# Hybrid trunk kernel on 8 cores: retention's decayed queries made in one go, and its gated product moved from VectorE to GpSimd (first group)

## Chip, cores and metric

One Trainium2 chip, all 8 of its cores, each with its own sequences and no exchange between them. The metric is the time of one execution in device microseconds, that of the slowest core. A core has five engines with queues of their own: TensorE (PE in the rows; PEld are its weight loads), VectorE (DVE), ScalarE (ACT), GpSimd (POOL) and SyncE (SP). They wait for each other through semaphores only.

## The reference, cut to what matters

Two trunk layers. In each, a normalised input goes through one projection whose columns feed retention, a Mamba-2 state space part and an RG-LRU; their outputs are concatenated, projected and added; a gated MLP follows. The change touches retention:

```python
q, k, v = heads(q, H_RET), heads(k, H_RET), heads(v, H_RET)      # 6 heads of 64
o, rf, rb = bidir_scan(q, k, v, v, la_f, la_b, s_ret[:, 0], s_ret[:, 1])
mu = mean(o); var = mean(square(o - mu))                          # per head
o = ((o - mu) * rsqrt(var + EPS)).reshape(Bsz, T, W_RET)
y_ret = o * p['ret_norm_g'] * silu(g)
```

In the scan, a query also reads the state carried into its chunk, scaled by the decay since the chunk's start: `einsum('bhnik,bhni,bhnkv->bhniv', q, exp(cum), s_prev)`, forwards and backwards.

## The kernel before, in words

A core holds 6 segments of 256 tokens, in two groups: the first (g = 0) has 4 segments, 1024 tokens, the second (g = 1) has 2. The program runs layer 0 group 0, layer 0 group 1, layer 1 group 0, layer 1 group 1. Each engine's order of instructions is written out by hand (pe_program, act_program, dve_program, pool_program, sp_program); `tick(name, key)` signals a step and `at(name, key)` is what a wait refers to. `Marks` counts the signals of each name.

Retention of the first group is in pe_ret0, act_ret0, dve_ret and pool_ret0:

- TensorE projects v, k and q, transposes k and q (line 741) and makes the four segment states (`states`, line 760, signal pe_rkv). It projects the gate g (line 793), of which ScalarE makes SG with Silu (line 1448), between "centred" copies of the carried states (line 1429). VectorE meanwhile chains the states from segment to segment (lines 1798 to 1867, the state chain) and masks the scores of words 0 and 1 on the way.
- GpSimd makes Qs, the queries times the decay table rdec, for the forward and the backward direction: two instructions for each segment (line 2279). There are two buffers Qs, so for segments 2 and 3 it waits until TensorE's matmuls of segments 0 and 1 have read them (pe_rin of words 4 and 5).
- The heads' loop (pe_heads) has 12 words w: token half tb = w // 6, feature chunk fc = w // 2 % 3, segment s = 2 tb + w % 2. For each, TensorE makes the scores (line 684), VectorE multiplies them by the decay mask (`masked`, line 1834, 128x1024), TensorE multiplies them by the values (line 718) and adds the carried part from Sbf and Qs (line 725, signal pe_rin).
- After every second word a norm y (0 to 5) follows: ScalarE squares (line 1387), TensorE makes the variance (line 696), ScalarE takes logarithm (line 1393) and exponential (line 1395) into rstd[y % 2], and VectorE's `normed` makes y's product with the gain and that root (line 1877, signal dve_ryt), then the gated product with SG into ycT (line 1879, signal dve_ry). VectorE's order is masks of words 2 and 3, norm 0, masks of 4 and 5, norm 1, and so on to norm 5.
- The logarithm of norm y waits until rstd[y % 2] is free, that is for dve_ry of norm y - 2.

Behind the loop come the RG-LRU's convolution (TensorE line 980, ScalarE 1482, VectorE 1917), the gates (TensorE 884, ScalarE 1500), z (TensorE 876) and the state space part. Weights come in pieces into six slots; GpSimd issues each load (line 534) once the piece that last used its slot has been used by TensorE. In pool_ret0 such issues (load_free) stand between the Qs of segments 0 and 1 and those of 2 and 3, and at the end.

SBUF is laid out by hand: an Arena with marks and releases places tiles over each other. Ktok, the keys in token order (8 chunks x 384, bf16), is read last by the state matmuls. The region is used next by the RG-LRU's xc. The second group has a layout and programs of its own (act_norms and dve_ret are shared by both groups).

## Time and profile before

| | us |
|---|---|
| median of 3 runs | 1756.2 |
| lowest and highest of them | 1755.34, 1911.31 |
| the profiled execution's own time | 1754.52 |
| its span on core 0, the slowest | 1753.0 |
| spans of the other seven cores | 1736.4 to 1751.2 |
| busy on core 0: TensorE | 1412.6 (81%) |
| VectorE | 1188.3 (68%) |
| ScalarE | 971.0 (55%) |
| GpSimd | 246.3 (14%) |

The span is the time from the first to the last instruction that the profiler recorded on a core; the execution's own time includes what lies around it. Times in the rows are counted from the span's start.

### The profile page before, as it was taken

What the parts mean: (1) busy time and instruction counts of PE and PEld (TensorE: products, weight loads), DVE (VectorE), ACT (ScalarE), POOL (GpSimd) and SP (SyncE); (2) the same over time, 40 slices, a digit from 0 to 9 for tenths busy, and PEclk for the clock granted to TensorE, in tenths of its full rate; (3) what the DMA queues carried; (4) which work ended last, traced back from release to release, by engine and by line L of the source; (5) the groups of instructions that cost most, each with busy time, mean ns of one, the idle gap of its engine ahead of it and who ended that gap; (6) DMA issues with size and microseconds to landing.
All of it is one profiled execution on the core that took longest, in us unless ns stands there. A gap on an engine that the chain in (4) does not pass through costs nothing.

```text
span 1753.0 us, 31185 instructions; the slowest of 8 cores (1736.4 to 1753.0 us)
## 1 busy us (share of the span) xinstructions
PE 1412.6 (81%) x10866; PEld 958.6 (55%) x10866; DVE 1188.3 (68%) x1884; ACT 971.0 (55%) x1670; POOL 246.3 (14%) x334
## 2 busy tenths in 40 slices
PE   2487755679998989689998685577999897968987
PEld 0244443548886545348644354454888654544863
DVE  2496577748997346739958657874899834674974
ACT  4374765656555447435655676565655545654552
POOL 2431014000000200210023301400000020021000
PEclk7698976889999989799999898688999999979999
DMA  8921146893333332279753113647323244128964
GB/s 191 183 56 29 32 74 127 138 159 59 57 58 72 59 65 38 54 128 172 139 92 66 38 28 68 128 83 127 66 50 58 55 80 75 24 53 131 177 121 161
DMA packets 48378, 156.61 MB, mean 89 GB/s; under 512 B 13792, under 2 KB 21856, under 8 KB 38496
## 3 DMA queue, kind: packets, MB, share of 16 engines
q0 software_dynamic: 25344, 130.65, 43.5%
q1 hardware_dynamic: 22880, 23.96, 4.4%
q8 instruction: 90, 1.47, 0.3%
q14 instruction: 64, 0.52, 0.1%
HBM read 271.84 MB, written 13.39 MB: 163 GB/s over the span
## 4 chain that ended last, share of the span: by engine, by line
PE 33%; DVE 28%; issue 19%; ACT 10%; DMA 7%; DVEq 1%; POOL 1%; SPq 1%; ACTq 0%; POOLq 0%
PE psd L670 10%; DVE uacc L2241 10%; DMA wbuf<-wpk 5%; DVE actT L2233 5%; PE psd L1220 3%; PE psd L1253 3%; PE psd L866 3%; DVE cacc L1942 2%; PE psd L823 2%; ACT Sbf L1429 1%; ACT Wd L1624 1%; DVE uacc L2243 1%; DVEq L108 1%; PE psd L876 1%; DMA xT<-xT 1%
## 5 line engine op out<-in xcount | busy, mean ns | idle before, releaser
L1253 PE MATMUL psd<-h2T,wbuf 128*128 128x258 bf16 x4224 | 478.1, 274 | 8.9 <-DVE h2T L1902 8.4
L1253 PEld LDWEIGHTS psd<-h2T,wbuf 128*128 128x128 bf16 x4224 | 408.7, 98 | 78.6 <-issue 18.1
L670 PE MATMUL psd<-actT,wbuf 128*128 128x512 bf16 x1056 | 244.6, 391 | 23.9 <-DVE uacc L2243 19.6
L534 POOL DMA_DIRECT2D wbuf<-wpk x156 | 83.9, 539 | 1249.6 <-PE psd L1253 468.1
L1717 ACT ACTIVATE uacc<-psd,pk 128x512 f32<-128x512 f32 x264 | 196.2, 767 | 41.9 <-PE psd L1253 41.3
L2243 DVE SCALAR_TENSOR_TENSOR uacc<-psd,pk,uacc 128x512 f32<-128x512 f32 x264 | 198.1, 750 | 27.4
L2241 DVE SCALAR_TENSOR_TENSOR uacc<-psd,pk,uacc 128x512 f32<-128x512 f32 x264 | 196.2, 743 | 13.6 <-ACT uacc L1717 13.6
L2157 DVE SCALAR_TENSOR_TENSOR xT<-psd,modT,xT 128x512 f32<-128x512 f32 (+1 forms) x112 | 74.8, 670 | 186.7 <-PE psd L670 124.2
L670 PEld LDWEIGHTS psd<-actT,wbuf 128*128 128x128 bf16 x1056 | 105.6, 101 | 153.6 <-issue 40.7
L1707 ACT ACTIVATE uacc<-uacc 128x512 f32<-128x512 f32 x132 | 83.2, 630 | 180.7 <-DVE uacc L2243 180.7
L1220 PE MATMUL psd<-ycT,wbuf 128*128 128x512 bf16 (+1 forms) x512 | 96.1, 338 | 14.4 <-DMA wbuf<-wpk 10.3
L1942 DVE SCALAR_TENSOR_TENSOR cacc<-psd,pk,cacc 128x512 f32<-128x512 f32 x126 | 92.9, 748 | 19.0 <-ACT cacc L1508 8.7
L866 PE MATMUL psd<-hT,wbuf 128*128 128x259 bf16 x672 | 96.0, 306 | 4.4 <-ACT gi L1500 2.7
L2233 DVE TENSOR_TENSOR actT<-uacc,uacc 128x512 bf16<-128x512 f32 x132 | 89.9, 681 | 1.2 <-ACT uacc L1707 1.2
L866 PEld LDWEIGHTS psd<-hT,wbuf 128*128 128x128 bf16 x672 | 71.5, 109 | 22.0 <-issue 5.5
L1220 PEld LDWEIGHTS psd<-ycT,wbuf 128*128 128x128 bf16 x512 | 50.6, 100 | 53.4 <-issue 24.3
L774 PE MATMUL psd<-wbuf,hT 128*128 128x384 bf16 x384 | 72.0, 339 | 7.4 <-ACT hT L1349 6.9
L1279 ACT ACTIVATE sq<-xT 128x512 bf16<-128x512 f32 (+1 forms) x64 | 32.8, 516 | 64.0 <-DVE xT L2157 64.0
L2080 DVE TENSOR_TENSOR As<-psd,Wd 128x768 bf16<-128x768 f32 x48 | 45.4, 952 | 28.0 <-PE psd L1098 27.9
L1624 ACT ACTIVATE Wd<-psd 128x768 f32<-128x768 f32 x48 | 38.7, 807 | 45.4 <-PE psd L1075 42.5
L1834 DVE TENSOR_TENSOR Am<-psd,rmask 128x1024 bf16<-128x1024 f32 x36 | 42.7, 1217 | 27.0 <-PE psd L684 20.9
L1072 PE MATMUL psd<-NEG,identb 128*128 128x384 bf16 x96 | 35.9, 374 | 26.7 <-ACT Wd L1624 26.1
(263 smaller groups left out, 2211.1 us busy)
## 6 DMA issues: line engine op xcount, KB each, us to landing
wbuf<-wpk POOLq DMA_DIRECT2D x76, 1024.0 KB, 14.6
wbuf<-wpk POOLq DMA_DIRECT2D x32, 704.0 KB, 7.5
wbuf<-wpk POOLq DMA_DIRECT2D x24, 768.0 KB, 7.6
xT<-xT SPq DMA_DIRECT2D x24, 256.0 KB, 9.9
yT<-yo SPq DMA_DIRECT2D x24, 256.0 KB, 2.1
o_ssd<-Sst SPq DMA_DIRECT2D x24, 192.0 KB, 2.8
wbuf<-wpk POOLq DMA_DIRECT2D x8, 512.0 KB, 8.9
wbuf<-wpk POOLq DMA_DIRECT2D x16, 256.0 KB, 8.3
```

The source lines that it names most:

```text
L534: e.dma_start(out=wbuf[s][:, 0:nk * ncols], in_=wpk_d[pl][:, off:off + nk * ncols]).then_inc(*tick(f"w{s}", i, by=16))
L670: ins = e.matmul(out=ps[bank][:, :], lhsT=wv[:, kc, :], rhs=bufs[g].actT[:, kc, tb * 512:(tb + 1) * 512], start=(kc == 0), stop=(kc == 21))
L866: ins = e.matmul(out=pair(out)[:, s2, 0:259], lhsT=wv[:, kc, fc * 128:(fc + 1) * 128], rhs=hT[:, kc, 2 * p + s2, 0:259], start=(kc == 0), ...
L1220: ins = e.matmul(out=ps[1 + i % 5][:, 0:tile.n], lhsT=wv[:, kc, :], rhs=B.ycT[:, kc, tile.t0:tile.t0 + tile.n], start=(kc == 0), stop=(kc ...
L1253: ins = e.matmul(out=pair(pd[u % 4])[:, s2, 0:258], lhsT=wv[:, kc, j * 128:(j + 1) * 128], rhs=B.h2T[:, kc, 2 * p + s2, :], start=(kc == 0 ...
L1707: e.activation(out=ug[:], in_=ug[:], func=AF.Silu).then_inc(*tick("act_silu", l, g, i))
L1717: e.activation(out=ua[:], in_=pair(pd[u % 4])[:, :, 1:257], func=AF.Identity, scale=pk[:, l, wc:wc + 1], bias=pk[:, l, wb:wb + 1]).then_in ...
L1942: ins = e.scalar_tensor_tensor(out=ca[:], in0=x3[:, :, tap:tap + 256], scalar=pk[:, l, wc + tap:wc + tap + 1], in1=ca[:], op0=ALU.mult, op ...
L2157: e.scalar_tensor_tensor(out=xT[:, fc, ts_], in0=ps[bank][:, 0:n], scalar=modT[:, l, col0 + fc, g:g + 1], in1=xT[:, fc, ts_], op0=ALU.mult ...
L2233: e.tensor_tensor(out=B.actT[:, UNITS[g][i][0], UNITS[g][i][1] * 512:(UNITS[g][i][1] + 1) * 512].rearrange("p (a b) -> p a b", a=2), in0=B ...
L2241: e.scalar_tensor_tensor(out=ua[:], in0=u3[:, :, 0:256], scalar=pk[:, l, wc:wc + 1], in1=ua[:], op0=ALU.mult, op1=ALU.add).then_inc(*tick( ...
L2243: e.scalar_tensor_tensor(out=ua[:], in0=u3[:, :, 2:258], scalar=pk[:, l, wc + 2:wc + 3], in1=ua[:], op0=ALU.mult, op1=ALU.add).then_inc(*t ...
```

## The change

In the first group's layout the two further Qs buffers ("late") are placed over Ktok, which has exactly their size, so that each of the four segments has its own. GpSimd makes Qs for all four segments one after the other; before segment 2 it waits for pe_rkv of segment 3 (the last reader of Ktok) in place of the two waits for pe_rin. The issue of loads after the gate's piece, which stood behind segment 1, is left to the one after segment 3. TensorE reads `R.Qs[s]`.

The gated product of each norm of the first group is made by GpSimd, behind the Qs, when dve_ryt is signalled; the signal is one of pool_Qs. VectorE keeps it in the second group. `gated_out(l, g, y)` names whichever signal holds, for ScalarE's logarithm of norm y + 2 and for its later writes over the region.

```diff
--- before.py
+++ after.py
@@ -233,6 +233,11 @@
             assert AR.top <= mixer
             AR.release(mixer)
             R.Ktok = AR.alloc("Ktok", [128, nch, 384], BF16)
+            behind = AR.mark()
+            AR.release(mixer)
+            late = [AR.alloc(f"Qs{i}", [128, 2, 3, 256], BF16) for i in (2, 3)]
+            assert AR.top <= behind
+            AR.release(behind)
             R.Vp = AR.alloc("Vp", [128, nch, 6, 128], BF16)
             R.Vs = AR.alloc("Vs", [128, 4, 2, 384], BF16)
             R.QT = AR.alloc("QT", [128, 3, ntok], BF16)
@@ -250,7 +255,7 @@
             R.rt1 = [AR.alloc(f"rt1{i}", [128, 384], F32) for i in range(2)]
             R.rt2 = [AR.alloc(f"rt2{i}", [128, 384], F32) for i in range(2)]
             AR.release(proj)
-            R.Qs = [AR.alloc(f"Qs{i}", [128, 2, 3, 256], BF16) for i in range(2)]
+            R.Qs = [AR.alloc(f"Qs{i}", [128, 2, 3, 256], BF16) for i in range(2)] + late
             R.A = [AR.alloc(f"Am{i}", [128, 2, 2, 256], BF16) for i in range(2)]
             R.sq = AR.alloc("rsq", [128, 512], BF16)
             chain = AR.mark()
@@ -722,7 +727,7 @@
                     q.wait_ge(*at("act_Sbf", l, nseg - 2))
                     q.wait_ge(*at("dve_rSbf", l))
                     for d in range(2):
-                        ins = e.matmul(out=oc, lhsT=R.Sbf[:, s, d, fc, :], rhs=R.Qs[s % 2][:, d, fc, :], start=False, stop=(d == 1))
+                        ins = e.matmul(out=oc, lhsT=R.Sbf[:, s, d, fc, :], rhs=R.Qs[s][:, d, fc, :], start=False, stop=(d == 1))
                     ins.then_inc(*tick("pe_rin", l, w))
             variance(3 * ntb - 1)
 
@@ -1387,7 +1392,7 @@
                 e.activation(out=R.sq[:], in_=ps[4 + y % 2], func=AF.Square).then_inc(*tick("act_rsq", *K, y))
                 q.wait_ge(*at("pe_rvar", *K, y))
                 if y >= 2:
-                    q.wait_ge(*at("dve_ry", *K, y - 2))
+                    q.wait_ge(*gated_out(l, g, y - 2))
                 elif g == 0 and y == 0:
                     q.wait_ge(*at("dve_rS", l, 3))
                 e.activation(out=R.rstd[y % 2][:], in_=ps[6], func=AF.Ln, bias=epsT[:]).then_inc(*tick("act_rln", *K, y))
@@ -1474,7 +1479,7 @@
             K = (l, g)
             if g == 1:
                 q.wait_ge(*at("out_ret", *K, nseg - 1, 1))
-                q.wait_ge(*at("dve_ry", *K, 3 * ntb - 1))
+                q.wait_ge(*gated_out(l, g, 3 * ntb - 1))
             for i in range(2 * ntb):
                 j, p = divmod(i, ntb)
                 wc = PK_LCW + j * 4
@@ -1529,6 +1534,8 @@
                     if u < 2:
                         copied(2 * u)
                         copied(2 * u + 1)
+                    else:
+                        q.wait_ge(*gated_out(l, g, 5))
                     gates(u)
                     if u == 1:
                         tap0(0)
@@ -1875,8 +1882,9 @@
                 yt = R.rstd[y % 2]
                 q.wait_ge(*at("act_rrs", *K, y))
                 e.scalar_tensor_tensor(out=yt[:], in0=ps[4 + y % 2], scalar=pk[:, l, PK_RNG + fc:PK_RNG + fc + 1], in1=yt[:], op0=ALU.mult, op1=ALU.mult).then_inc(*tick("dve_ryt", *K, y))
-                q.wait_ge(*at("dve_ryt", *K, y))
-                e.tensor_tensor(out=B.ycT[:, fc, t], in0=yt[:], in1=R.SG[:, fc, t], op=ALU.mult).then_inc(*tick("dve_ry", *K, y))
+                if g == 1:
+                    q.wait_ge(*at("dve_ryt", *K, y))
+                    e.tensor_tensor(out=B.ycT[:, fc, t], in0=yt[:], in1=R.SG[:, fc, t], op=ALU.mult).then_inc(*tick("dve_ry", *K, y))
 
             if g == 1:
                 q.wait_ge(*at("dve_tab", l, "mask"))
@@ -2260,6 +2268,9 @@
                 ins = e.tensor_tensor(out=R.Vs[:, c % 4, d, :].rearrange("p (a b) -> p a b", a=6), in0=R.Vtok[:, c, :].rearrange("p (a b) -> p a b", a=6), in1=bc(rend[:, d, c % 2, :].unsqueeze(2), [128, 6, 64]), op=ALU.mult)
             ins.then_inc(*tick("pool_Vs", *K, c))
 
+        def gated_out(l, g, y):
+            return at("pool_Qs", l, "y", y) if g == 0 else at("dve_ry", l, g, y)
+
         def pool_ret0(q, e, l, R):
             K = (l, 0)
             q.wait_ge(*at("act_tab", l, "end"))
@@ -2273,14 +2284,17 @@
             q.wait_ge(*at("act_rT", *K, 15))
             q.wait_ge(*at("act_tab", l, "dec"))
             for s in range(4):
-                if s >= 2:
-                    q.wait_ge(*at("pe_rin", l, 6 * ((s - 2) // 2) + 4 + s % 2))
+                if s == 2:
+                    q.wait_ge(*at("pe_rkv", *K, 3))
                 for d in range(2):
-                    ins = e.tensor_tensor(out=R.Qs[s % 2][:, d, :, :], in0=R.QT[:, :, s * 256:(s + 1) * 256], in1=rdec[:, d, :, :], op=ALU.mult)
+                    ins = e.tensor_tensor(out=R.Qs[s][:, d, :, :], in0=R.QT[:, :, s * 256:(s + 1) * 256], in1=rdec[:, d, :, :], op=ALU.mult)
                 ins.then_inc(*tick("pool_Qs", l, s))
-                if s == 1:
-                    load_free(q, e, rank[l, 0, ("g",)])
             load_free(q, e, rank[l, 0, ("z",)] - 1)
+            for y in range(6):
+                tb, fc = divmod(y, 3)
+                t = slice(tb * 512, (tb + 1) * 512)
+                q.wait_ge(*at("dve_ryt", *K, y))
+                e.tensor_tensor(out=bufs[0].ycT[:, fc, t], in0=R.rstd[y % 2][:], in1=R.SG[:, fc, t], op=ALU.mult).then_inc(*tick("pool_Qs", l, "y", y))
 
         def pool_ret1(q, e, l, R):
             K = (l, 1)
```

## Rows read from the trace of the kernel before

**Rows 1.** Spans and granted clocks, two of the eight cores.

```profile
...
core 0: 1753.0 us, clock 0.898
...
core 2: 1739.4 us, clock 0.915
...
```

**Rows 2.** Chain of waits in order of time: start us, us, what.

```profile
...
150.72 3.27 POOL Qs L2279 x2
...
991.41 5.82 POOL Qs L2279 x3
...
```

**Rows 3.** TensorE's timeline (start, us, what, [idle before]), the two waits for Qs.

```profile
...
154.12 0.38 PE L725 MATMUL psd<-Qs,Sbf 128*128 128x256 bf16 x2 [1.61 <-POOL Qs L2279]
...
997.36 0.59 PE L725 MATMUL psd<-Qs,Sbf 128*128 128x256 bf16 x2 [1.54 <-POOL Qs L2279]
...
```

**Rows 4.** VectorE's timeline in the heads' loop, layer 0.

```profile
...
142.53 0.75 DVE L1877 SCALAR_TENSOR_TENSOR rrstd<-psd,pk,rrstd 128x512 f32<-128x512 f32 x1 [1.94 <-ACT rrstd L1395]
143.38 0.69 DVE L1879 TENSOR_TENSOR ycT<-rrstd,SG 128x512 bf16<-128x512 f32 x1
143.99 2.35 DVE L1834 TENSOR_TENSOR Am<-psd,rmask 128x1024 bf16<-128x1024 f32 x2
...
147.10 2.14 DVE L1879 TENSOR_TENSOR ycT<-rrstd,SG 128x512 bf16<-128x512 f32 x1
149.16 2.34 DVE L1834 TENSOR_TENSOR Am<-psd,rmask 128x1024 bf16<-128x1024 f32 x2
152.23 0.75 DVE L1877 SCALAR_TENSOR_TENSOR rrstd<-psd,pk,rrstd 128x512 f32<-128x512 f32 x1 [0.72 <-ACT rrstd L1395]
...
158.94 2.35 DVE L1834 TENSOR_TENSOR Am<-psd,rmask 128x1024 bf16<-128x1024 f32 x2
...
```

**Rows 5.** VectorE's timeline in the heads' loop, layer 1.

```profile
...
985.89 0.75 DVE L1877 SCALAR_TENSOR_TENSOR rrstd<-psd,pk,rrstd 128x512 f32<-128x512 f32 x1 [2.29 <-ACT rrstd L1395]
...
1002.76 2.35 DVE L1834 TENSOR_TENSOR Am<-psd,rmask 128x1024 bf16<-128x1024 f32 x2
...
1009.05 0.75 DVE L1877 SCALAR_TENSOR_TENSOR rrstd<-psd,pk,rrstd 128x512 f32<-128x512 f32 x1 [2.14 <-ACT rrstd L1395]
...
```

**Rows 6.** GpSimd's timeline, layer 0.

```profile
...
118.16 7.57 POOL L2279 TENSOR_TENSOR Qs<-QT,rdec 128x768 bf16<-128x768 bf16 x4 [4.33 <-ACT QT L1410]
135.14 0.59 POOL L534 DMA_DIRECT2D wbuf<-wpk  x1 [9.41 <-PE psd L793]
147.06 6.92 POOL L2279 TENSOR_TENSOR Qs<-QT,rdec 128x768 bf16<-128x768 bf16 x4 [11.32 <-PE psd L725]
...
```

**Rows 7.** Ahead of the loop: VectorE's state chain (both layers), then ScalarE's last SG.

```profile
...
120.39 1.82 DVE L1867 TENSOR_TENSOR KVs<-KVs,Sin 128x384 f32<-128x384 f32 x1
...
131.59 0.56 DVE L1867 TENSOR_TENSOR KVs<-KVs,Sin 128x384 f32<-128x384 f32 x1
138.23 2.36 DVE L1834 TENSOR_TENSOR Am<-psd,rmask 128x1024 bf16<-128x1024 f32 x2 [6.09 <-PE psd L718]
...
981.24 2.36 DVE L1834 TENSOR_TENSOR Am<-psd,rmask 128x1024 bf16<-128x1024 f32 x2 [5.37 <-PE psd L684]
...
135.06 1.09 ACT L1448 ACTIVATE SG<-psd 128x512 bf16<-128x512 f32 x2
...
```

**Rows 8.** GpSimd's group of Qs: line, shapes, count | busy us, mean ns.

```profile
...
L2279 POOL TENSOR_TENSOR Qs<-QT,rdec 128x768 bf16<-128x768 bf16 x16 | 29.5, 1869 | 30.6 <-PE psd L725 22.0 <-ACT QT L1410 8.7
...
```

**Rows 9.** ScalarE's logarithm of norm 2, layer 0.

```profile
...
150.72 0.69 ACT L1393 ACTIVATE rrstd<-psd,epsT 128x512 f32<-128x512 f32 x1 [0.99 <-PE psd L696]
...
```

**Rows 10.** Stretches: us, busy and counts by engine, PEclk, DMA share, GB/s.

```profile
...
136.00:151.00 15.00, 10.91 (x65) 7.00 (x66) 10.62 (x10) 6.03 (x10) 3.94 (x3) 0.77 0.39 72
...
994.00:1001.00 7.00, 5.21 (x25) 3.02 (x24) 3.97 (x5) 1.73 (x3) 3.22 (x2) 0.51 0.01 2
...
290.00:310.00 20.00, 13.33 (x111) 8.72 (x110) 10.52 (x13) 8.01 (x13) 0.81 (x2) 0.63 0.17 62
...
330.00:350.00 20.00, 9.48 (x195) 7.81 (x194) 12.36 (x21) 11.41 (x34) 1.59 (x3) 0.72 1.01 165
...
```

## The prediction

> **What bounds the kernel now.** I read the spans of the cores first [rows 1]: core 0 is the slowest, 1753.0 us, at a mean granted clock of 0.898; core 2 took 1739.4 us at 0.915. So I follow core 0. Next the chain of waits in order of time [rows 2]: in the loop over the retention heads of the first group it passes from ScalarE to VectorE, and then through GpSimd's making of Qs, in both layers (a piece of 3.27 us in the first, one of 5.82 us in the second). GpSimd is busy 14% of the whole span, so it isn't its load but its place in the order that counts. TensorE's timeline says the same from the other side [rows 3]: its matmul with Qs (line 725) waited 1.61 us for GpSimd in layer 0 and 1.54 us in layer 1.
>
> VectorE's timeline [rows 4, 5] shows the loop's period. A pair of masked scores (line 1834) takes 2.35 us, then the norm (line 1877) 0.75 and the gated product (line 1879) 0.69 us. But the product that ran beside GpSimd's Qs took 2.14 us, while the pair of masks at 149.16 (2.34 us) and the norm at 152.23 (0.75) kept their durations beside the same GpSimd work [rows 4, 6]. The norm reads one operand from PSUM and the mask too; the product reads both from SBUF.
>
> **The Trainium skill on that.** The pair of facts is a rule of the Trainium skill ("SBUF — State Buffer", section "Who interferes with whom"): a VectorE instruction with two SBUF inputs and a GpSimd instruction that reads SBUF share one read interface, and the later one blocks until the first is done, while one with a single SBUF input is untouched. By that rule the trace agrees. Its "Perfetto Trace Analysis", section "Optimizing Scalar/DVE Operations", warns that offloading between these two might not help for that reason. By the warning taken alone part 2 would give nothing, 1750.7 us, which is in the range of rival a); by the finer rule, and by the rows of mask and norm, it costs the new loop nothing, since only masks and norms are left on VectorE there.
>
> **Part 1: all four Qs at once.** GpSimd's first four instructions of a layer (segments 0 and 1) took 7.57 us from 118.16 [rows 6]. The other four, held back until TensorE has read the two buffers, began at 147.06 and took 6.92 us. Now the second half follows at once: 118.16 + 2 x 7.57 = 133.3 us. Their first reader is in the heads' loop, which opens after 136.15 [rows 7]; segments 2 and 3 are read some 14 us later. The new wait (TensorE's last state matmul) is over before 118, because the queries' last transposes come after it. Both stalls of 1.6 us go, and VectorE's products lose the blocking.
> What the moved half meets: VectorE's state chain. With Qs beside it an addition of line 1867 took 1.82 us, without it 0.56 [rows 7]; 1.26 us for each such instruction. Of those with two SBUF inputs there are seven after 126 us (line 1850, four of line 1858, 1865, 1867). Bounds: nothing, and at most what GpSimd has left, 7.57 us. The chain ended at 132.15 and VectorE then stood idle 6.09 us until the pair at 138.23; in layer 1 the idle time was 5.37 [rows 7]. What opens the loop is ScalarE: its last gate function of SG ran at 135.06 to 136.15 [rows 7]. Four such blockings, as many as GpSimd has instructions in that half, make 5.0 us, inside both idle times; the worst case would cost 1.5 us in layer 0 and 2.2 us in layer 1. I take nothing. The load that GpSimd issued at 135.14 [rows 6] comes after the four Qs as before; delayed by a blocked GpSimd it loses a microsecond or two, and its piece (the first xbc) is used only behind the loop.
>
> **Part 2: the gated product on GpSimd.** It leaves VectorE six times a layer. From the norm's start to the next mask's was 142.53 to 143.99, 1.46 us; without the product and the wait between the two it is 0.75 less the overlap of 0.08 with which the next instruction starts (147.10 + 2.14 against 149.16), 0.67 us [rows 4]. So 0.79 us go for each undisturbed one. The product on GpSimd isn't in the trace. The nearest row is Qs, 1869 ns for 768 elements, 2.4 ns each, so 1.25 us for 512 [rows 8]. Bounds: 0.7 us (VectorE's own) and 1.9 us (the whole Qs instruction). I take 1.3. New wait: ScalarE's logarithm y into rstd waits for product y-2. Queued behind it are the exponential and the square of the next norm, and TensorE's variance matmul waits for these. The logarithm starts 1.5 us ahead of its norm (150.72 against 152.23) [rows 9], product y-2 ends 0.85 + 1.3 us after norm y-2 starts, and two norms are at least 5.9 us apart: a slack of 2 us and more, so the wait costs nothing (it would from a product of some 3.5 us on).
>
> **The sum.** Three times carry the loop: 2.27 us from the start of a pair of masks to the earliest next norm (2.35 less 0.08); 1.46 before, 0.67 now, from a norm to the next pair; and the chain from a pair's start over the heads' matmuls, square, variance, logarithm and exponential to its norm: 1002.76 to 1009.05, 6.3 us, at full clock [rows 5]. At the lower of the clock's levels it was longer: the pair of 143.99 reached its norm at 152.23, 8.2 us [rows 4].
> Layer 0, from the norm at 142.53 (which stays): pair 143.20, norm 145.47, pair 146.14, norm 149.50 (the chain of 143.20), pair 150.17, norm 152.44, last pair 153.11. Before, the last pair began at 158.94: 5.8 us. Layer 1, from 985.89, in the same steps: last pair 996.47 against 1002.76: 6.3 us. Together 12.1 us.
> By the same steps with 1.46 kept and GpSimd's stall and blocking away the last pairs are at 155.48 and 998.84: part 1 gives 3.5 + 3.9 = 7.4 us, part 2 the other 4.7.
> Less, where the clock is lower: before, each layer had a stretch at the lower clock (0.77 granted over 136 to 151, 0.51 over 994 to 1001) [rows 10]. If one pair of each layer stays at 8.2 us, the last pairs come at 155.0 and 998.4, and 3.9 + 4.4 = 8.3 us are left. I take the middle, 10.2 us.
>
> **What is late next.** Behind the loop come matmuls for the RG-LRU, VectorE's convolution, and weight loads that are issued when TensorE has used a piece. The DMA engines were busy for 0.17 of the time from 290 to 310 us, and full from 330 to 350 [rows 10]. The full stretch thus starts from triggers behind the loop, and moves with it. I take all 10.2 us to the end. The profiled execution took 1754.5 us (span 1753.0 and 1.5 around it), so it becomes 1744.3. The median of the runs shown, 1756.2, lies 1.7 above it: 1746.0 us.
>
> **Rivals.**
> a) Half of it: the loop stays bound by ScalarE's chain and the lower clock, so that the product's move gives next to nothing, or the blocked state chain takes 1.5 to 2.2 us a layer. For it: VectorE waited 0.72 us for ScalarE's exponential in the old loop [rows 4]. Against: that wait followed on a blocked product and a pair at the lower clock. Part 1 alone: 1756.2 - 7.4 = 1749, with the blocking 1746.0 + 3.7 = 1749.7.
> b) Given back later: a weight load that isn't triggered by TensorE's progress sets the next stage; then nothing is left, 1755 to 1756. For it: the DMA engines are full in the later stretch [rows 10]. Against: the nearly free one ahead of it.
> c) Slower: the granted clock. Place: the stages behind both loops, where TensorE's clock fell between both levels. Price: cores 0 and 2 differ by 0.017 and 13.6 us [rows 1], 0.8 us for each 0.001. From a fall of 0.013 below 0.898 on it eats the gain; with 0.020, 16.0 - 10.2 = 5.8 us slower, 1762. For it: other timing of the gaps gives other spells. Against: nothing in the change makes TensorE less dense; the lowest and median run and the profiled execution lie within 1.7 us.
> d) It doesn't do what it says: the product on GpSimd paces the loop. It would need over 3.5 us each, against 1.9 at most [rows 8]; at 5 us a norm the old period is back, 1756.
> e) More than the sum: no lower clock in the loop (12.1 us) and 0.008 more of it behind (6.4 us by c)'s price), 1738.
>
> **How the numbers follow.** The forecast has 0.66, a) 0.13, b) 0.07, c) 0.07, d) 0.01, e) 0.06. The forecast's own range is 1742 to 1748 (12.1 and 8.3 us, and 1 to 2 us of the measurement). To leave no more than 2 in 10 outside I reach half into e) and over a) to near b): 1739 to 1754. 2% of 1756.2 are 35 us, about what a measurement of this kernel can tell from no change; no case comes near: 0.02 faster (an e) far beyond what I see), 0.96 within, 0.02 slower.
>
> **What would show it.** Right: eight Qs instructions of GpSimd in a row in each layer, over some 15 us and done before the heads' first matmul; no wait of line 725 for GpSimd; norms 2.9 to 3.9 us apart; GpSimd products of 1.2 to 1.5 us; from the first norm to the last pair 10.6 to 12.5 us in place of 16.4 and 16.9; VectorE idle before the loop for less than 6.1 and 5.4 us, but not zero. Wrong: a wait of ScalarE's logarithm for GpSimd; the loop starting later than ScalarE's last SG allows; the distance from the loop's end to the end of the layer longer than before by more than 3 us; a mean clock of core 0 below 0.89.

## The result, and the profile after

The changed kernel took 1753.0 us (median of 22 runs, 1748.6 the lowest), the kernel before 1757.3 us in the same comparison: a ratio of 0.9974, interval 0.9962 to 0.9986, or 4.6 us less (2.5 to 6.7). Both kernels have executions of 1850 us and more, in which one die ran slower; the medians here and below still count them, the ratios and the means over executions leave them out. 1753.0 us lies inside the stated range of 1739 to 1754, but only because that range was made wide: 4.6 us is less than half of the 10.2 us that were forecast. So the first question is where the loops stand, and the second where the rest went.

The spans and clocks, three of the eight cores of the changed kernel:

```profile
core 0: 1736.2 us, clock 0.918
...
core 3: 1753.5 us, clock 0.900
...
core 5: 1742.5 us, clock 0.901
```

Core 3 sets the time, 11.0 us behind the next one. Core 0, whose rows stood ahead of the prediction, is 16.8 us shorter than before [rows 1]. First the loops on it. GpSimd's timeline, first group of layer 0:

```profile
117.71 14.85 POOL L2290 TENSOR_TENSOR Qs<-QT,rdec 128x768 bf16<-128x768 bf16 x8 [4.33 <-ACT QT L1415]
134.64 0.59 POOL L539 DMA_DIRECT2D wbuf<-wpk  x1 [2.08 <-PE psd L798]
142.93 1.15 POOL L2297 TENSOR_TENSOR ycT<-rrstd,SG 128x512 bf16<-128x512 f32 x1 [7.70 <-DVE rrstd L1884]
145.84 1.16 POOL L2297 TENSOR_TENSOR ycT<-rrstd,SG 128x512 bf16<-128x512 f32 x1 [1.76 <-DVE rrstd L1884]
```

These answer to [rows 6]: eight Qs in one run over 14.85 us, done at 132.56, before TensorE's first matmul with Qs (136.39); and a gated product takes 1.15 us (1155 ns is the mean of all twelve). VectorE's timeline over the same loop (against [rows 4]):

```profile
137.75 2.36 DVE L1841 TENSOR_TENSOR Am<-psd,rmask 128x1024 bf16<-128x1024 f32 x2 [2.32 <-PE psd L723]
142.03 0.75 DVE L1884 SCALAR_TENSOR_TENSOR rrstd<-psd,pk,rrstd 128x512 f32<-128x512 f32 x1 [1.92 <-ACT rrstd L1400]
142.69 2.35 DVE L1841 TENSOR_TENSOR Am<-psd,rmask 128x1024 bf16<-128x1024 f32 x2
144.96 0.74 DVE L1884 SCALAR_TENSOR_TENSOR rrstd<-psd,pk,rrstd 128x512 f32<-128x512 f32 x1
...
149.05 0.75 DVE L1884 SCALAR_TENSOR_TENSOR rrstd<-psd,pk,rrstd 128x512 f32<-128x512 f32 x1 [1.09 <-ACT rrstd L1400]
...
152.80 2.35 DVE L1841 TENSOR_TENSOR Am<-psd,rmask 128x1024 bf16<-128x1024 f32 x2
...
```

The last pair of masks comes 10.77 us after the first norm, where it came 16.41 us after it. In layer 1:

```profile
956.88 4.68 DVE L1865 SCALAR_TENSOR_TENSOR Sbf<-Smean,Sin 64x192 bf16<-64x192 f32 x4
...
966.10 2.36 DVE L1841 TENSOR_TENSOR Am<-psd,rmask 128x1024 bf16<-128x1024 f32 x2 [2.16 <-PE psd L689]
970.74 0.75 DVE L1884 SCALAR_TENSOR_TENSOR rrstd<-psd,pk,rrstd 128x512 f32<-128x512 f32 x1 [2.29 <-ACT rrstd L1400]
...
983.00 2.35 DVE L1841 TENSOR_TENSOR Am<-psd,rmask 128x1024 bf16<-128x1024 f32 x2
```

12.26 us, where it was 16.87. The state chain in front of the loops did pay for the Qs beside it. Its four instructions of line 1865 took 4.68 us together; in the kernel before, where they are line 1858 and no Qs ran beside them, they took 1.26 us:

```profile
128.50 1.26 DVE L1858 SCALAR_TENSOR_TENSOR Sbf<-Smean,Sin 64x192 bf16<-64x192 f32 x4
```

But VectorE still stood idle 2.3 and 2.2 us before the first pair, where it had 6.1 and 5.4 [rows 7]: the cover held. The clock in the loop (columns as in [rows 10]):

```profile
136.00:151.00 15.00, 10.73 (x84) 7.65 (x82) 10.24 (x11) 7.88 (x12) 3.36 (x3) 1.00 0.48 85
```

1.00 where it was 0.77. Now the mean of the eight cores and of two profiles of each kernel (before_again and after_again are second profiles), both layers together. From the first norm to the last pair of masks, the stretch of the prediction's sum, it was 33.2 us before and 23.1 after: 10.2 us less, just what was taken. From the first norm to VectorE's first convolution behind the loop it was 49.8 us before and 37.9 after: 11.9 us less. The 1.8 us more come behind the last pair, where VectorE had two further gated products in each layer; the sum stopped short of them. This second stretch is called "the loops" from here on. They gave more than was forecast, so the loss is behind them.

Two places show it. The first is core 3. VectorE's timeline there, layer 1, where the state scan starts:

```profile
1104.06 4.83 DVE L1950 SCALAR_TENSOR_TENSOR cacc<-psd,pk,cacc 128x512 f32<-128x512 f32 x6
1108.81 8.02 DVE L2064 TENSOR_TENSOR Sst<-S0s,flags 128x768 f32<-128x768 f32 x1
1116.93 0.96 DVE L2077 TENSOR_TENSOR Sst<-Sst,smT 128x768 f32<-128x768 f32 x1
```

and GpSimd's, same core:

```profile
1104.20 0.53 POOL L539 DMA_DIRECT2D wbuf<-wpk  x1 [3.14 <-PE psd L1162]
1104.74 1.62 POOL L2320 TENSOR_TENSOR Vss<-XStok,dte 128x384 bf16<-128x384 bf16 x2
1106.30 1.84 POOL L2324 MEMSET E<- 128x1024 f32 x2
1108.11 7.89 POOL L2320 TENSOR_TENSOR Vss<-XStok,dte 128x384 bf16<-128x384 bf16 x10
1120.81 2.33 POOL L2320 TENSOR_TENSOR Vss<-XStok,dte 128x384 bf16<-128x384 bf16 x2 [4.80 <-PE psd L1094]
```

The same on core 0, GpSimd and then VectorE:

```profile
1093.09 1.61 POOL L2320 TENSOR_TENSOR Vss<-XStok,dte 128x384 bf16<-128x384 bf16 x2 [1.87 <-DVE ycT L1999]
...
1097.60 1.27 DVE L2064 TENSOR_TENSOR Sst<-S0s,flags 128x768 f32<-128x768 f32 x1
```

A product of two SBUF operands that takes 1.27 us on core 0 lasts 8.02 us on core 3; it is called a long start of the scan below. GpSimd's run of ten products began 0.7 us ahead of it, and the block ends when GpSimd stops (1116.0) to wait for TensorE, which waits for this state. That is 6.7 us on the core that sets the time; the next core is 11.0 us behind. By the Trainium skill ("SBUF — State Buffer", "Who interferes with whom") the later of two such instructions is blocked until the earlier is done; the trace shows the block lasting over a whole run of ten. In the second profile of the changed kernel it stands on four cores, and three of these (1, 2 and 5, spans 1749.4, 1748.5, 1748.6) are the three slowest. In two profiles of the kernel before, one core of 16 has it.

Which of the two engines comes first does not decide it: on core 0 as well GpSimd was in the middle of its run. What differs is a few tenths of a microsecond. GpSimd's first product there waits for a gated product of VectorE (line 1999), and VectorE reaches the scan's start 4.67 us after that. The eight profiles without a wait at this place (both kernels twice, qs_only, gate_only, after_pad and after_fill below) have 128 such starts. In the 119 short ones GpSimd began 0.15 to 0.22 us behind the end of line 1999; in the nine long ones it began 0.29 to 1.31 us behind it, each time because it was still issuing a weight load, as at 1104.20 above. Why a run that starts so much later keeps VectorE out is not shown.

The second place is behind the up-projection of layer 1's first group. TensorE's timeline, core 0, before and then after:

```profile
1394.16 11.00 PE L670 MATMUL psd<-actT,wbuf 128*128 128x512 bf16 x44 [5.26 <-DVE uacc L2243]
```

```profile
1376.88 12.52 PE L675 MATMUL psd<-actT,wbuf 128*128 128x512 bf16 x44 [5.28 <-DVE uacc L2251]
```

These are the first 44 matmuls of the down-projection. Behind the same idle time they take 1.5 us more. The granted clock over them was 0.88 before and 0.77 after:

```profile
1394.20:1405.10 10.90, 10.90 (x45) 4.75 (x46) 1.75 (x6) 4.59 (x9) 0.00 (x0) 0.88 0.30 62
```

```profile
1376.90:1389.40 12.50, 12.50 (x45) 5.10 (x46) 1.77 (x6) 4.60 (x9) 0.00 (x0) 0.77 0.25 47
```

From the up-projection's end to VectorE's first step of the next retention all 16 traces of the changed kernel have 39.8 us; the 16 of the kernel before have 38.1 or 39.8, 38.9 in the mean, and the stage behind it, to the next norm, is longer too (33.7 against 33.1). The two lengths are two lengths of the low clock: over all profiles without fillers, first groups of both layers, it stood at its lower level for 3.4 us in each of the 52 stages of 38.1 to 38.4 us, and for 6.8 us in each of the 92 of 39.5 to 40.0 us.

### The profile page after: what moved, and what is told of

It is laid out like the page before. It is cut to its first block, busy times and chain, and to the rows that moved or that the text cites. A ratio compares the mean times of both kernels' runs of the same rounds, so it can differ in the third digit from the quotient of the medians.

```text
span 1753.5 us, 31184 instructions; the slowest of 8 cores (1733.6 to 1753.5 us)
## 1 busy us (share of the span) xinstructions
PE 1410.2 (80%) x10866; PEld 957.3 (55%) x10866; DVE 1191.5 (68%) x1872; ACT 970.5 (55%) x1670; POOL 256.5 (15%) x346
## 3 DMA queue, kind: packets, MB, share of 16 engines
q0 software_dynamic: 25344, 130.65, 43.5%
## 4 chain that ended last, share of the span: by engine, by line
PE 35%; DVE 27%; issue 18%; ACT 11%; DMA 7%; DVEq 1%; SPq 1%; POOL 0%; ACTq 0%; POOLq 0%
PE psd L675 11%; DVE uacc L2249 9%; DMA wbuf<-wpk 6%; DVE actT L2241 4%; PE psd L1258 4%; PE psd L1225 3%; PE psd L871 3%; PE psd L828 2%; DVE cacc L1950 2%; ACT Wd L1631 1%; ACT Sbf L1434 1%; DVE uacc L2251 1%; PE psd L1077 1%; PE psd L881 1%; DVEq L108 1%
## 5 line engine op out<-in xcount | busy, mean ns | idle before, releaser
L2249 DVE SCALAR_TENSOR_TENSOR uacc<-psd,pk,uacc 128x512 f32<-128x512 f32 x264 | 196.6, 745 | 15.1 <-ACT uacc L1724 15.1
L1284 ACT ACTIVATE sq<-xT 128x512 bf16<-128x512 f32 (+1 forms) x64 | 32.8, 515 | 63.2 <-DVE xT L2165 63.2
```

The lines of the kernel that those rows point to most:

```text
L2249: e.scalar_tensor_tensor(out=ua[:], in0=u3[:, :, 0:256], scalar=pk[:, l, wc:wc + 1], in1=ua[:], op0=ALU.mult, op1=ALU.add).then_inc(*tick( ...
```

## The experiments

Mean spans are over the eight cores of one profile, whose spans scatter by 5 to 10 us, so that one mean is uncertain by about 2 us and a difference of two by about 3. The kernel before has 1746.1 and the changed one 1739.5 (two profiles each), 6.6 us less. "Stage" figures are worked out from the traces, from the start of one named instruction to another's, mean of the eight cores.

**before_again, after_again.** Both kernels once more. 

> The kernel before, unchanged, for a second profile. Theory A: the later stages of layer 1 come out as in the first profile within 1 us in the mean of the cores. A rival, that the profiled pair shows chance only, expects stages to change between two profiles of one kernel by as much as between the two kernels (5 us in sum).

> The changed kernel, unchanged, for a second profile. Theory A: loop 18.4 and 19.3 us again, and in layer 1 the stages behind the loop again some 5 us longer in sum than before's. The rival of chance: the extra 5 us shrink to 1 or less in one of the two profiles.

Measured: mean spans 1746.7 and 1739.3, where the first profiles had 1745.5 and 1739.8; loops 49.8 and 38.1 us. From layer 1's first convolution to the end the kernel before took 741.2 and 742.7 us, the changed one 746.4 and 745.8. The two profiles of the kernel before differ by 1.5 us, a little more than expected, the two kernels by 4.2 in the mean. The loss behind the loops isn't one profile's chance.

**qs_only.** The norm's product goes back to VectorE, all four Qs stay in one go.

```diff
-                if g == 1:
-                    q.wait_ge(*at("dve_ryt", *K, y))
-                    e.tensor_tensor(out=B.ycT[:, fc, t], in0=yt[:], in1=R.SG[:, fc, t], op=ALU.mult)...
+                q.wait_ge(*at("dve_ryt", *K, y))
+                e.tensor_tensor(out=B.ycT[:, fc, t], in0=yt[:], in1=R.SG[:, fc, t], op=ALU.mult)...
...
```

GpSimd's six products go, and `gated_out` names VectorE's signal again.

> All four Qs in one go, the gated product left on VectorE. From the first norm to the first convolution the old kernel takes 25 us a layer (mean of the cores), the new one 18.4 and 19.3. The prediction's steps expect here 3.5 and 3.9 us less than the old kernel, so 21 to 21.5 us, and no wait of TensorE for Qs. Theory A (the loop gives what was summed, and TensorE's clock in the stages behind gives part of it back): the loop falls by 7.4 us in all, the time by about 3 us. Theory B (the loss is in the loop itself, at the product on GpSimd): nearly the whole 4.4 us of the full change are already here.

Measured: 1751.3 us, ratio 0.9979 (0.9953 to 1.0004), loops 43.5 us, 6.4 less than before. Mean span 1741.0; over ten executions 1740.5, where the kernel before had 1745.8 on the same chip. The loops give what theory A said; the time's interval holds both theories. In the time this half of the change is already worth as much as the whole.

**gate_only.** Two buffers for Qs as before; GpSimd makes the products, and the first two of them ahead of its second half of Qs.

```diff
+            for s in range(4):
+                if s >= 2:
+                    product(s - 2)
+                    q.wait_ge(*at("pe_rin", l, 6 * ((s - 2) // 2) + 4 + s % 2))
...
+            for y in range(2, 6):
+                product(y)
```

> The gated product on GpSimd (products 0 and 1 placed ahead of the Qs of segments 2 and 3), the two Qs buffers and their waits kept. By the prediction's steps it removes 0.79 us a norm and the product's blocking beside Qs, but Qs 2 and 3 now come up to 1.2 us later each: loop 22 to 24 us, 1 to 3 us less a layer. Theory A: time 1 to 2 us less than before. Theory B: no gain or slower, since TensorE waits longer for Qs.

Measured: 1757.5 us, 1.0007 (0.9989 to 1.0026), loops 45.6 us, 4.2 less than before, mean span 1745.9. The time is nearer to theory B, no gain, though its interval just reaches theory A's 1 to 2 us; and theory B's wait was real: TensorE waited for Qs for 7.5 us on core 0, where it had been 3.1. But the loops still got shorter, so the loss is not in them; behind them nearly all of this kernel's 4.2 us is gone. The stage behind layer 1's up-projection has 39.8 us on all eight cores here, and 38.6 in the mean in qs_only.

**after_lock.** The suspected lock-out of core 3 taken away: GpSimd's second pair of products waits for the state that the scan starts from.

```diff
+                if n == 1:
+                    q.wait_ge(*at("dve_S", *K, -1, "new"))
```

> The changed kernel, but GpSimd starts the second pair of its products for the state scan only after VectorE has written the state that the scan starts from (one wait). Theory C (part of what the loops give is lost on some cores to a lock-out: VectorE's start of the state scan, 1.27 us alone, stands for 7.7 to 8.7 us beside GpSimd's products; seen on 5 of 16 cores in two profiles of the changed kernel and on 1 of 16 in two of the kernel before): no start of the scan over 3 us on any core, mean span of the cores 1.6 to 2 us under the changed kernel's 1739.5, time 1750 to 1751 us, ratio to before 0.9955 to 0.997. Rival D (the lock-out hits cores that wait for something else soon after): the long starts go, and mean span and time stay within 0.5 us of the changed kernel's. Rival E: GpSimd's late start delays its products and so the scan, +1 to +2 us.

Measured: 1746.9 us, ratio 0.9947 (0.9928 to 0.9966), under the range of the theory. VectorE's timeline, core 3:

```profile
1103.76 0.95 DVE L2064 TENSOR_TENSOR Sst<-S0s,flags 128x768 f32<-128x768 f32 x1
```

0.95 us on all cores in both layers. But the profile's mean span (1739.1) fell by less than expected: from the first convolution to the end of the scan's start the two layers together got 2.6 us shorter, and from there to the first attend, VectorE's first masked scores of the state space part, they got 1.8 longer. GpSimd starts its run later now; that this is why was not tested. Over its five executions the mean span is 1736.8, where the kernel before had 1746.6 on the same chip. The wait takes away long starts, and where one falls on the slowest core the metric pays for it in full.

**before_lock.** The same wait in the kernel before.

> The same one wait in the kernel before. Theory C: hardly any lock-out to remove (1 of 16 cores), so mean span 0 to 0.5 us under 1746, ratio 0.9985 to 1.000; taken with after_lock the change is then worth 6 to 8 us, nearer to the 12 us of the loops. Rival D: both kernels with the wait differ by as much as without it, 5 to 6 us.

Measured: 1757.6 us, 0.9990 (0.9955 to 1.0024), mean span 1748.8, over nine executions 1747.1: nothing in the time, as there was hardly a long start to remove. With the wait in both kernels the change is worth 7.6 us by the quotient of the ratios (1 to 14) and 10.3 us in the mean span over executions (8 to 13); the theory had 6 to 8, rival D 5 to 6. And a side result: the stage behind layer 1's up-projection took 39.7 us on all eight cores, as in the changed kernel. In this one profile a wait on another engine, 280 us earlier, set it to its long form.

**after_pad.** Twelve tiny memsets and waits in VectorE's queue, in place of the products that left it.

```diff
+            if g == 0:
+                for y in range(6):
+                    e.memset(ap=R.Sm[:, y:y + 1], constant=0.0).then_inc(*tick("dve_pad", *K, y))
+                    q.wait_ge(*at("dve_pad", *K, y))
```

> The changed kernel, with 12 short instructions and 12 waits put back into VectorE's queue per program, behind the last norm of group 0 (a memset of one element each), where nothing is late: as many queue entries as before. Theory F (VectorE's shorter queue shifts small stalls in later stages, and with them when TensorE's clock falls): the stage from the up-projection's end of layer 1 group 0 to the next retention goes back from 39.84 us on every core to about 38.8 us in the mean, the next one from 33.72 to 33.1, the middle up-projection from 159.4 to 158.9; mean span 1 to 2 us lower. Rival: those stages stay where they are, and the mean span is 0.3 to 0.5 us higher for the added instructions.

Measured: 1749.5 us, 0.9957 (0.9912 to 1.0003), mean span 1736.5, over ten executions 1738.8. The stages of layer 1 went back as expected (38.95, 32.8 and 159.0 us), while the same two of layer 0 now had their long form on all cores (39.6 and 33.9). The time doesn't settle it. Together with before_lock it speaks for a length that small shifts ahead pick, and against the number of VectorE's instructions as such.

**after_fill.** That choice taken away: TensorE works in the idle time ahead of the down-projection. Its 16 added matmuls are of no use to the output.

```diff
+                        if i == 0:
+                            q.wait_ge(*at("dve_up", l, g, 44 * ntb - 4))
+                            q.wait_ge(*at("dve_actT", l, g, UNITS[g].index((0, 0))))
+                            for f in range(16):
+                                e.matmul(out=ps[0][:, :], lhsT=onesb[:], rhs=B.actT[:, 0, 0:512], start=True, stop=True)
                         q.wait_ge(*at("dve_up", l, g, 44 * ntb - 1))
```

> The changed kernel, with 16 matmuls of 512 columns on data of no use in TensorE's idle 5.3 us between up- and down-projection of each group (one more use of PSUM, no output of it read). Theory G (what the shorter loops give is taken back where TensorE falls to its low clock behind this idle time): the first 44 matmuls of the down-projection of layer 1's first group take 9.5 to 10 us where they took 12.5, low clock in that stage under 3 us where it was 6.8; 1 to 2 us for each of the four groups, mean span 4 to 6 us under 1739.5, time 1746 to 1749 us. Rival: the clock falls elsewhere in the same amount, time within 1 us of the changed kernel's 1753.

Measured: 1740.7 us, 0.9882 (0.9844 to 0.9921), mean span 1727.0: 12.5 us less than the changed kernel, twice what was expected. The stages with the fillers and those right behind them are 11.4 us of it: 3.1 and 4.3 us up to the norms behind the first groups of layers 0 and 1, 2.1 behind layer 0's second group, 1.9 in the last down-projection. TensorE's timeline, core 0:

```profile
1365.73 3.40 PE L1270 MATMUL psd<-actT,onesb 128*128 128x512 bf16 x15 [0.24 <-issue]
1370.66 9.66 PE L675 MATMUL psd<-actT,wbuf 128*128 128x512 bf16 x43 [1.53 <-DVE uacc L2256]
```

The first group of the down-projection takes 9.66 us (12.52 before it), the stage of layer 1 36.9 us on every core, with no low clock in it. Two of the eight cores had a long start of the scan.

**after_both, before_both, qs_both.** The wait and the fillers together, in the changed kernel, in the kernel before, and with the first part of the change alone.

> The changed kernel with the wait of after_lock and the filler matmuls of after_fill. Theory H (what the loops give is lost at two places behind them: on some cores the long start of the state scan, and in the stretches behind the up-projection, whose length jumps by 1.9 us with the low clock): mean span of the cores 1725 to 1726 us, no start of the scan over 3 us, time 1734 to 1738 us. Rival: wait and fillers don't add up, mean span 1727 or more.

> The same wait and fillers in the kernel before. Theory H: the mean span falls from 1746 to 1737, so that the change is then worth 10.5 to 12 us in the mean of the cores (it was 6.6), as much as its two loops give; the ratio of after_both to before is 0.006 to 0.007 under this one's. Rival (the gain is lost in many small places, whatever the scan and the clock do): the two kernels differ by 6 to 7 us as before, and this one's mean span is 1732 to 1733.

> The same wait and fillers, with the first part of the change only (decayed q of all segments in one go; the product of each norm stays on VectorE). Theory H: half way, mean span 5 to 6 us over after_both's, since its loops measured 6.4 of the 12.0 us. Rival (the second part gives nothing behind the loops, as qs_only and the changed kernel, 0.9979 and 0.9974, would say): within 1.5 us of after_both.

```
              time      ratio (interval)          mean span  loops, both layers
before        1757.3    1                         1746.1     49.8
after         1753.0    0.9974 (0.9962, 0.9986)   1739.5     37.9
before_both   1748.4    0.9966 (0.9947, 0.9984)   1735.2     49.8
qs_both       1742.5    0.9928 (0.9907, 0.9949)   1732.1     42.4
after_both    1736.1    0.9886 (0.9865, 0.9908)   1727.2     37.8
```

The times of the last three rows are from one chip, with 1755.6 for the kernel before there. "Mean span" is that of the profiles. The quotient of the ratios of after_both and before_both is 0.9920, and with the two intervals added as independent ones 0.989 to 0.995: the change is worth 14 us (9 to 19) once the wait and the fillers are in both kernels, and 4.6 us (2.5 to 6.7) without them. By the medians it is 12.3 us. The loops give 11.9 and 12.0 us, so the theory holds in the time: the gain was made, and lost at these two places. Part by part it holds too: before_both to qs_both is 7.4 us in the loops and 5.9 in the medians, qs_both to after_both 4.6 and 6.4.

The mean spans of single profiles can't choose: 8.0 us, between the theory's 10.5 to 12 and the rival's 6 to 7, with an uncertainty of about 3. after_both's own profile, 1727.2, is on the side of its rival (1727 or more), before_both's, 1735.2, between both expectations. But the spans of all cores are on record for every execution, and they do choose. Means over executions on that chip:

```
               executions   mean span
before             14         1743.1
before_both        10         1737.9
qs_both             5         1733.0
after_both          4         1726.6
after_warm          4         1721.2
```

The change is worth 11.3 us in the mean span (10 to 13) with wait and fillers in both kernels, as much as the theory said and more than the rival's 6 to 7; its first part gives 4.9 us and its second 6.4, where the theory had 5 to 6 for the second and the rival less than 1.5. The stages in the profiles, both layers together:

```
us, mean of the cores                     before  after   before_both  after_both
the two loops                               49.8   37.9      49.8        37.8
first convolution to first attend          265.1  266.8     265.1       265.7
layer 0, up-projection's end to next norm   72.0   72.7      70.1        70.1
layer 1, the same                           72.0   73.6      70.1        69.2
up-projections of the first groups         317.9  318.3     317.8       318.2
layer 0's second group, behind its last up  47.7   47.8      45.4        45.4
the last down-projection                    58.3   58.2      56.3        56.3
all the rest                               863.3  864.2     860.6       864.5
```

The second to the fourth row gave back 4.0 of the 5.3 us that the plain pair lost; with wait and fillers they take 0.3 us off. What is left is 3.9 us in "all the rest", 2.3 of them ahead of layer 0's first norm. It is mostly the scatter of one profile: over the executions above the two kernels are 3.3 us further apart than in these two profiles.

**after_warm.** after_both, and fillers also in TensorE's idle spells ahead of the out-projection of each first group.

```diff
+            if g == 0:
+                for f in range(32):
+                    e.matmul(out=ps[0][:, 0:128], lhsT=onesb[:], rhs=identb[:], start=True, stop=True)
             turn(nch - 1)
+            if g == 0:
+                for f in range(14):
+                    e.matmul(out=ps[0][:, 0:128], lhsT=onesb[:], rhs=identb[:], start=True, stop=True)
```

> after_both, with 46 more matmuls of 128 columns on data of no use in TensorE's two idle spells (3.8 and 1.8 us) between the end of the state scan's outputs and the out-projection of each first group, whose first 8 matmuls run at the low clock. If the fillers raise the clock there: 1.5 us less in each of the two stages, mean span 3 us under after_both's. If not (too little work to raise it, or the fillers delay the last transpose): 0 to +1 us.

Measured: 1729.3 us (four runs, 1728.6 to 1731.1), ratio 0.9854 (0.9833 to 0.9875), mean span 1720.5. TensorE's timeline on core 0, after_both and then after_warm, the out-projection's first 32 matmuls in layer 1:

```profile
1167.52 9.19 PE L1225 MATMUL psd<-ycT,wbuf 128*128 128x512 bf16 x32 [1.45 <-ACT ycT L1661]
```

```profile
1149.80 3.57 PE L1156 MATMUL psd<-identb,onesb 128*128 128x128 bf16 x32
1153.83 0.33 PE L1121 MATMUL psd<-identb,unb 128*128 128x128 bf16 x3 [0.46 <-ACT unb L1691]
1154.00 0.94 PE L1160 MATMUL psd<-identb,onesb 128*128 128x128 bf16 x14
1155.61 7.07 PE L1231 MATMUL psd<-ycT,wbuf 128*128 128x512 bf16 x32 [0.67 <-ACT ycT L1667]
```

2.1 us less; the granted clock over these 32 matmuls was 0.76, and 1.00 with the fillers ahead. The stage from the last attend to the up-projection fell from 58.9 to 57.2 us in layer 0 and from 54.5 to 52.0 in layer 1: 4.2 us in all where 3 were expected. This version is 26 us faster than the kernel before in the medians of one chip.

## Why the prediction was wrong

**Part 1, 7.4 us: right in the loops.** Eight Qs in a row took 14.85 us (15.1 worked out). TensorE's matmul with Qs waited for GpSimd no more. Up to the last pair of masks, where the sum ends, it gave 5.9 us alone in qs_only and 6.5 in qs_both; up to the convolution 6.4 and 7.4. The cost to the state chain was hidden, as said, and the idle times shrank by 3.8 and 3.2 us, which shows that the blocking was real (3.4 us in the four instructions of line 1865 alone) and its cover needed.

**Part 2, 4.7 us: right in the loops.** The product took 1.15 us (1.3 estimated), the logarithm never waited for it, and the step from qs_both to after_both is 3.7 us up to the last pair and 4.6 up to the convolution. Where the prediction set two places of the Trainium skill against each other, the rule in "SBUF — State Buffer" ("Who interferes with whom") held in the loop; by the warning in "Perfetto Trace Analysis" ("Optimizing Scalar/DVE Operations") this part would have given nothing there.

**The clock in the loop, 10.2 taken of 12.1: right.** Up to the last pair of masks the two loops gave 10.2 us (5.5 and 4.7). That this is the taken middle to the tenth is luck, as the middle was a choice between two bounds. The low clock in the first group's loop fell with the stalls, from 8.5 and 8.1 us to 0.9 and 2.6 (up to the convolution, mean of the cores, two profiles). Where no low spell was left the last pair came 10.8 us after the first norm (10.6 summed), elsewhere 12.1 to 12.5. In layer 1 a pair of masks was split by a short low spell, which is why it kept 12.3 us on core 0 where 10.6 was summed. Columns as above, core 0:

```profile
973.00:975.00 2.00, 2.00 (x12) 1.43 (x11) 1.42 (x2) 0.25 (x1) 0.44 (x1) 0.52 0.00 0
975.00:977.00 2.00, 1.89 (x10) 1.18 (x8) 1.23 (x1) 0.60 (x1) 0.71 (x1) 0.62 0.00 0
977.00:979.00 2.00, 1.79 (x16) 1.52 (x17) 1.23 (x1) 1.17 (x2) 0.00 (x0) 1.00 0.00 0
```

**"I take all 10.2 us to the end": this step failed.** It argued from weight loads alone: full DMA stretches start from triggers behind the loop, and so they move along. Nothing speaks against that part. But it treated everything else behind the loop as rigid. It isn't in two ways. VectorE's start of the state scan can be locked out by GpSimd for 8 us, and a few tenths of a microsecond in GpSimd's start decide it. And the down-projection and the stage behind it have two lengths each, 1.4 to 1.7 us apart, the first by whether TensorE's clock is low for 3.4 or 6.8 us around its idle 5.3 us. With both places removed from both kernels the change is worth 14 us (9 to 19) in place of 4.6, and 11.3 in the mean span. One of the prediction's own signs of being wrong shows the same: behind layer 1's loop the program took 4.2 us longer to its end, and the sign was set at 3. That the lock-out is more frequent because of the change is not shown: 5 of 32 starts had it in two profiles of the changed kernel, 1 of 32 before; over all kernels without the wait it is 7 of 64 with both parts of the change, 1 of 16 with the first part alone and none of 16 with the second.

**The rivals.** The time landed between a) and b). Not by a)'s mechanism: the loop didn't stay bound by ScalarE. b) had the right shape, a gain given back later, but its carrier, a weight load that sets the next stage, was not seen; what the traces show of one is the 0.5 us for which its issue holds up GpSimd ahead of the scan. d) and e) did not come: the product took 1.15 us, and nothing was gained behind the loops. c) was the nearest in kind, other timing of gaps making other spells of the clock, but it was priced by the mean clock of one core against another's, 0.8 us for each 0.001. That price failed: core 0's clock rose from 0.898 to 0.918, worth 16 us by it with no loop gain at all, and core 5 has 0.901 at 1742.5 us, core 3 0.900 at 1753.5 us. A mean clock says little; the clock over a stage that TensorE bounds says much.

**The slowest core.** The forecast subtracted a gain of core 0 from a time that is the largest of eight spans. The mean span fell by 6.6 us, the time by 4.6. A random 6.7 us on one core of eight can be a full loss in the maximum, as on core 3; that this is the whole difference of 2 us is not shown.

## What to carry to other kernels

A gain in one loop has to be followed into the stages behind it: list there the stages whose length differs from core to core in one profile of the old kernel (here 38.1 or 39.8 us), because a shift can settle them at the long end. Where VectorE starts a chain with an operation on two SBUF operands while GpSimd has a long run of such operations before it, order the two by a wait. And where TensorE idles for 4 to 5 us ahead of a stretch that it bounds, matmuls of no use are worth a trial: 16 of them at four places took 12.5 us off the changed kernel's mean span, while they and the wait took only 5.2 us off the kernel before. Last, when the metric is the largest of eight spans, take the mean of the spans over all executions as well: it settled here what single profiles could not.

## What the runs showed of the hardware

- The lock-out of VectorE by GpSimd isn't bounded by one GpSimd instruction. It lasted 7.7 to 8.7 us in nine of 128 starts, over a run of some ten instructions, up to GpSimd's next wait. In the other 119 the two engines took turns: VectorE's product took 1.27 us (0.95 with nothing beside it), and the GpSimd product behind it 1.54 in place of 0.82. Beside Qs four instructions of VectorE took 4.68 us that took 1.26 alone.
- TensorE came back from its idle time at the lower of its two clock levels (0.50 of full speed, so 1.2 of 2.4 GHz) and stayed there for the first 5 us of the changed kernel's down-projection:

```profile
1376.90:1379.00 2.10, 2.10 (x6) 0.78 (x7) 0.90 (x2) 1.14 (x3) 0.00 (x0) 0.50 1.03 184
1379.00:1382.00 3.00, 3.00 (x9) 1.04 (x8) 0.00 (x0) 3.00 (x7) 0.00 (x0) 0.50 0.34 65
...
1385.00:1389.00 4.00, 4.00 (x20) 1.78 (x19) 0.62 (x4) 0.00 (x0) 0.00 (x0) 1.00 0.00 0
```

- TensorE's granted clock over the first 11 to 12.5 us of work behind 5.3 us of idle time was 0.88 or 0.77 by the trace, 1.00 with 3.4 to 3.6 us of filler in that idle time (after_both):

```profile
1374.30:1384.00 9.70, 9.68 (x45) 4.49 (x46) 1.92 (x6) 4.76 (x9) 0.00 (x0) 1.00 0.30 61
```

- Ahead of the out-projection, with 46 matmuls of 128 columns in its idle time, 4.5 us in all, TensorE took 2.1 us less for the next 32.
- With a wait in GpSimd's queue ahead of the scan, which changed no time by itself, a stage 280 us later had its long form on all eight cores of a profile; without it 7 of 16.
